# Twelve adaptive dots taken out of the second block and put into the attention steps and ahead of the reloaded input

## The diff under test

Eight single dots are put into attention steps (after the step's own work), and two dual entries (four dots) ahead of the wait for the reloaded input. `ADA_LAT` rises from 42 to 54, so twelve blocks leave the ring and are loaded by GpSimd's queue instead. In `ADA_SEQ` the last eight single blocks of layer 0 come before its second sixteen dual blocks. `ADA_AT` loses the twelve dots: seven in the second block's first projections, five in the even output projection. The last chunk of the output projection (`w_out3`) takes six entries, of which four are single, in place of four dual ones.

```diff
 ADA_SEQ = [(0, _k, True) for _k in range(16)] + [(0, _k, False) for _k in range(32, 40)]
-ADA_SEQ += [(0, _k, True) for _k in range(16, 32)] + [(0, _k, False) for _k in range(40, 48)]
+ADA_SEQ += [(0, _k, False) for _k in range(40, 48)] + [(0, _k, True) for _k in range(16, 32)]
 ADA_SEQ += [(1, _k, False) for _k in range(48)]
...
 ADA_FIRST = {"in": 8, "in_x0": 4, "in_x1": 2, "conv": 2, "rope0": 1, "rope1": 3, "rope2": 4,
-             "w_out0": 4, "w_out1": 4, "w_out2": 4, "w_out3": 4, "search": 2}
+             "x_again": 2, "w_out0": 4, "w_out1": 4, "w_out2": 4, "w_out3": 6, "search": 2}
...
-ADA_PLACE += [("early", "xc", "xn0", "xn1")[_n % 4] for _n in range(18)]
+ADA_PLACE += [("early", "xc")[_n % 2] for _n in range(8)]
+ADA_PLACE += [("xn0", "xn1", "early", "xc")[_n % 4] for _n in range(20)] + ["early", "xc"]
+
+ADA_STEPS = (3, 6, 8, 10, 12, 14, 16, 18)
...
-ADA_AT["l_q", 0] = (0, 0, 0, 2)
+ADA_AT["l_q", 0] = (0, 0, 0, 0)
 for _step in (("l_q", 1), ("l_k", 0), ("l_k", 1)):
-    ADA_AT[_step] = (1, 1, 1, 0)
+    ADA_AT[_step] = (0, 1, 0, 1) if _step[1] else (0, 1, 0, 0)
 ADA_AT["l_v", 0] = ADA_AT["l_v", 1] = (1, 1, 1, 1)
-ADA_AT["l_g", 0] = (3,)
+ADA_AT["l_g", 0] = (2,)
...
-    ADA_AT["w_even", _c] = ((0, 0, 1, 1), (1, 1, 1, 1), (1, 1, 1, 0), (1, 1, 1, 0))[_c]
+    ADA_AT["w_even", _c] = ((0, 0, 0, 1), (0, 1, 0, 1), (0, 1, 0, 1), (0, 1, 0, 1))[_c]
...
-                    rows = COND1 if n < ADA_LAT else [COND_LAT[(n >= 68) + (n >= 80)]]
+                    rows = COND1 if n < ADA_LAT else [COND_LAT[(n >= 73) + (n >= 80)]]
...
                     m = TS(MIX[:, 8 + h, tt * P:(tt + 1) * P], bank(("pv", i))[:, 0:P], column("attn_g", h), None, ALU.mult)
                     give(m, ("pv", i))
-
+                if step in ADA_STEPS:
+                    ada_dots(1)
+
+            ada_dots(ADA_FIRST["x_again"])
             for tt in range(TT):
                 dve.wait_ge(sem(f"x_loaded{tt}"), 32)
```

## The computation

```python
def first_block(x, ...):
    h = rms_norm(x, mix_norm_g);  proj = h @ w_in            # 2048 -> 2880
    attn = mla_group(...)          # 8 heads, causal, blocks of 128 queries
    rec = rglru_group(...)         # convolution, gates, linear scan
    mixed = concat([rms_norm(attn, ...), rms_norm(rec, ...)])
    x = x + mixed @ w_out
    return x + peer_ffn(rms_norm(x, ffn_norm_g), ...)  # top 16 of 16384 experts a head, rows gathered

def ada_params(cond, w, b):        # w is 2048 x 6144: three vectors of 2048
    mod = silu(cond) @ w + b
    return split(mod, 3)

def second_block(x, c, ctx, c_ctx, ada_w, ...):
    for layer in range(2):
        sh_l, sc_l, g_l = ada_params(c, ada_w[layer], ada_b[layer])
        sh_c, sc_c, g_c = ada_params(c_ctx, ada_w[layer], ada_b[layer])
        xm_l = x_lat * (1.0 + sc_l) + sh_l
        xm_c = x_ctx * (1.0 + sc_c) + sh_c
        # layer 0: projections, mLSTM scan, pooling, w_out_even; layer 1: gated spatial mixer, w_out_odd
        x_lat = layer_norm(ALPHA * x_lat + g_l * (y_l @ w_out[layer]), ...)
    return x_lat
```

## Baseline

| | |
|---|---|
| median of three runs | 2618.11 us |
| profiled execution | 2618.13 us, span 2616.3 us |
| TensorE busy | 2164.5 us (83%) |
| VectorE busy | 2060.7 us (79%) |
| ScalarE busy | 679.9 us (26%) |
| GpSimd busy | 1131.0 us (43%) |
| chain that ended last, by engine | PE 46%, DMA 18%, DVE 16%, POOL 12%, issue 7% |
| mean DMA rate | 323 GB/s |

### Its profile

One profiled execution on the slowest core, in us unless ns is written; L12 is line 12 of the kernel. 1 busy time (PEld: TensorE's weight loads), 2 busy tenths in 40 slices (PEclk: granted clock), 3 DMA queues, 4 the chain that ended last, 5 costly groups with the idle time before them and its releaser, 6 DMA issues.

```text
span 2616.3 us, 23133 instructions
## 1 busy us (share of the span) xinstructions
PE 2164.5 (83%) x8406; PEld 1472.8 (56%) x8406; DVE 2060.7 (79%) x2582; ACT 679.9 (26%) x1149; POOL 1131.0 (43%) x641
## 2 busy tenths in 40 slices
PE   8999999896004666778787888799999999999997
PEld 5877558655001222344443333379778887788886
DVE  6886797988997997687886777789865689777666
ACT  2054110100000000332540000133524444544343
POOL 0000003555586678767887776730255640000000
PEclk9999999898557888888779989899999999999999
DMA  9663879999999999999999999978843458777552
GB/s 377 263 263 129 331 290 375 387 421 422 407 422 421 397 408 420 420 417 407 359 310 404 393 387 370 386 290 310 321 188 129 172 204 349 292 293 289 192 202 104
DMA packets 126977, 845.16 MB, mean 323 GB/s; under 512 B 22507, under 2 KB 23019, under 8 KB 25195
## 3 DMA queue, kind: packets, MB, share of 16 engines
q0 software_dynamic: 79776, 513.13, 49.1%
q1 hardware_dynamic: 43344, 308.04, 30.9%
q10 hardware_dynamic: 3744, 22.52, 2.2%
HBM read 909.36 MB, written 2.10 MB: 348 GB/s over the span
## 4 chain that ended last, share of the span: by engine, by line
PE 46%; DMA 18%; DVE 16%; POOL 12%; issue 7%; ACT 1%; DVEq 0%; POOLq 0%; ACTq 0%; SPq 0%
PE psum L903 23%; DMA W<-in_peer_v,HT 7%; PE psum L1021 4%; DMA W<-in_peer_u,W 4%; POOL W L785 4%; POOL W L783 4%; DVE W L2450 3%; PE psum L859 3%; PE psum L1186 3%; PE psum L835 3%; POOL early_rows L783 3%; DMA early_rows<-in_peer_v,HT 3%; DVE early_rows L2450 2%; DMA early_rows<-in_peer_u,W 2%; DVE X L2592 2%
## 5 line engine op out<-in xcount | busy, mean ns | idle before, releaser
L1186 PE MATMUL psum<-W,HT 128*128 128x512 f32 x536 | 299.2, 711 | 311.0 <-ACT HT L1683 175.5
L903 PE MATMUL psum<-split,hi 128*128 128x512 f32 x1664 | 514.7, 390 | 3.1 <-DVE split L2102 3.1
L2450 DVE CUSTOM_DVE_ANT_0 W<-W,XN 128x2048 f32<-128x2048 f32 x148 | 335.1, 2290 | 73.3 <-DMA W<-in_peer_u,W 70.9
L1476 ACT ACTIVATE split<-ring 128x1024 fp32r<-128x1024 f32 x272 | 282.6, 1057 | 409.1 <-PE psum L903 290.3
L1186 PEld LDWEIGHTS psum<-W,HT 128*128 128x128 f32 x536 | 117.5, 228 | 479.9 <-issue 471.8
L785 POOL DMA_INDIRECT W<-in_peer_v,HT x173 | 317.3, 1834 | 91.4 <-issue 49.0
L903 PEld LDWEIGHTS psum<-split,hi 128*128 128x128 f32 x1664 | 311.6, 188 | 68.7 <-issue 3.2
L2102 DVE TENSOR_TENSOR split<-ring,split 128x1024 fp32r<-128x1024 f32 x206 | 247.0, 1224 | 124.1 <-ACT split L1476 123.1
L783 POOL DMA_INDIRECT W<-in_peer_u,W x148 | 249.2, 1684 | 179.4 <-DVE W L2450 71.1
L2592 DVE SCALAR_TENSOR_TENSOR X<-W,X 128x2048 f32<-128x2048 f32 x106 | 251.7, 2375 | 67.6 <-DMA W<-in_peer_v,HT 64.8
L2450 DVE CUSTOM_DVE_ANT_0 early_rows<-early_rows,XN 128x2048 f32<-128x2048 f32 x108 | 244.6, 2290 | 50.4 <-DMA early_rows<-in_peer_u,W 49.3
(11 more groups left out here) (409 smaller groups left out, 3582.6 us busy)
## 6 DMA issues: line engine op xcount, KB each, us to landing
ring<-in_ada SPq DMA_DIRECT2D x54, 1024.0 KB, 5.9
ring<-in_odd SPq DMA_DIRECT2D x48, 1024.0 KB, 6.0
ring<-in_peer_v SPq DMA_DIRECT2D x24, 1024.0 KB, 9.4
XN<-in_ada POOLq DMA_DIRECT2D x19, 1024.0 KB, 7.0
ring<-in_w_out SPq DMA_DIRECT2D x16, 1024.0 KB, 6.4
ring<-in_pq SPq DMA_DIRECT2D x16, 1024.0 KB, 9.6
ring<-in_c_v SPq DMA_DIRECT2D x16, 1024.0 KB, 9.5
ring<-in_c_k SPq DMA_DIRECT2D x16, 1024.0 KB, 7.3
```

Source lines behind the costliest of these rows:

```text
L903: m = nc.tensor.matmul(dst, lhs, rhs, start=(k == 0 and b == 0 and not (features and i % 2)), stop=(k == KD - 1 and b == 2 and not (featur ...
L1186: m = nc.tensor.matmul(o[0][c], DIAG[n % DIAGS], row[:, 512 * c:512 * c + 512], start=(n == 0), stop=False)
L1476: A(split[:, 2048 * (n % PIECES):2048 * (n % PIECES) + 1024], ring[:, at:at + 1024], ACT.Copy)\
L2450: V.tensor_tensor_reduce(out=row, in0=row, in1=xn3[:, tt, :], scale=1.0, scalar=0.0, op0=ALU.mult, op1=ALU.add, accum_out=PACT[:, c:c + 1])\
```

## On the chip

Run time stayed within half a per cent, up by 0.31%.

The changed kernel takes 2625.50 us (median of 20 runs, 2620.62 to 2632.39) against 2617.22 us (median of 20): the ratio is 1.0031, with a 95% interval of 1.0023 to 1.0039, so the kernel became about 8 us slower. The profiled execution took 2622.89 us.

A forecast was written before the change was run, and what follows sets the result against it. TensorE was taken as the chain in attention, and most second-block dots as running under matmuls. The sum, -4.5 us there and +2 us in attention, about -2.5 us, gave 2615 us, 2607 to 2622 eight times in ten.

The forecast's parts named there:

- a time within 0.2% as the likeliest case: Whole kernel: time within 0.2% of the kernel before, chance 0.56; faster by over 0.2% had 0.27, slower 0.17.
- lateness at the reload: Before the reloaded input: VectorE enters the projection perhaps 3 to 4 us late, costing little beside TensorE's 5.18 us of other work.
- The way to slower that the prediction named: Attention steps: dots delay scores and diagonals by 2.28 us; eight cost 8 us or more, ending near 2623 us; slower: 0.17.
- Filling an idle wait: Before the reloaded input: four dots of 9.1 us fill the 8.91 us in which VectorE idles.
- Attention: Attention steps: one dot in every second step nearly fits VectorE's idle time; attention ends about 2 us later.
- The second block: Second block: twelve dots fewer free 27 us of VectorE, but only 4 to 5 of TensorE's 7.7 us waits come back.

## Afterwards

### Why the prediction was wrong

The forecast was 2615 us, 2607 to 2622, with a time within 0.2% as the likeliest case; the change made the kernel slower, 2625.50 us against 2617.22.

**The main cause is that the change moves loads of adaptive weights into the stretch where the input is loaded again, so that the input lands late.** Before, VectorE went on 9.57 us after the input was asked for; in the changed kernel it took 16.67 us, with transfers at 423 GB/s between 275 and 305 us instead of 387 and then 288. TensorE therefore waited 4.13 us for the first finished columns of the output projection, and ran behind that wait at 1.2 instead of 2.4 GHz for some microseconds, which cost another 2.43 us. With every dot of the change in place but ten of its loads left out, the wait and the lower clock were gone and the kernel took 2617.59 us against 2618.01 before, a ratio of 1.0000; the whole change has 1.0031. So the loads are worth about 0.3%, 8 us, and the dots cost no more than what the second block gives back. The input is not the only transfer that was late: an adaptive block landed at 295.15 us, 0.55 us after VectorE would have used it. With the later adaptive loads held back until the input was in, VectorE waited 9.6 us for such a block instead, and the kernel took 2633.27 us.

**The step that failed** was the one on lateness at the reload: VectorE would enter the projection perhaps 3 to 4 us late, and this would cost little, since TensorE has 5.18 us of other work before it transposes the last features. Both halves were wrong. VectorE was 9.9 us late: 2.83 us because attention ended later, which delays TensorE as much, and 7.10 us because the input took 16.67 us instead of 9.57. Only the dots' own loads were thought of, and not what they would do to the 2 MB of the input in the same stretch. And the slack was read at the last transposes, while the first ones came earlier: before the change VectorE's add of the first chunk ended at 305.35 us and the transposes started at 308.91 us, so only 3.56 us were free there. VectorE's chain from the input to that add takes 25.32 us before and 25.96 us after (280.03 to 305.35, and 289.96 to 315.92), so a late input reached it undiminished: 7.10 us, and 0.64 us by which the chain was longer, less the free 3.56 us, give 4.18 us, and TensorE waited 4.13. The dots alone fit into the slack: with ten of the loads left out VectorE went on 11.85 us after the input was asked for, 2.28 us later than before, and TensorE did not wait. The matmuls of the later chunks left no time in which TensorE could catch up: the end of the projection was 9.5 us late.

The way to slower that the prediction named, eight dots costing 8 us or more in the attention steps together with their late loads, ends near 2623 us, close to what was measured, but not for its reason: attention ended 2.83 us later, and with all the dots and ten loads fewer nothing was lost.

**Filling an idle wait was only half free.** The prediction put four dots of 9.1 us into 8.91 us in which VectorE idled for the input, and they took 9.2 us there. But the wait was a transfer, and the filling needed transfers of its own. With the dots ahead of the reload alone, and none in attention, the kernel was 0.25% slower; with the attention dots alone, 0.27%. The second case shows it best: VectorE idled 14.1 us for the input and TensorE still waited 3.91 us. By these runs the costs do not add up, because either half alone puts the landing at about 17 us (17.08 and 17.14).

**The size fits a shared ceiling.** At 423 GB/s a block of 1024 KB takes 2.48 us. The kernel before has two adaptive blocks asked for shortly before the input. The changed one has those two and three more between 268.57 and 276.17 us: the estimate from these two numbers is 9.57 + 3 x 2.48 = 17.0 us, and 16.67 to 17.14 were measured in the four kernels with so many added around the input. With the later adaptive loads held back, so that one was added, it is 12.05 by the estimate, and 12.26 or a little less was measured. This close a fit is partly luck: the count was made after the measurements and leaves out blocks asked for later while the input was still under way (at 282.36 us, for example), and with only the two blocks around it the same input took 9.39 to 10.55 us in three traces. The Trainium skill, "DMA: Bandwidth & Descriptors", section "Queues, rings and completion order", states that each DMA engine takes turns between the queues that have work. The runs agree: with two loads moved away that stood behind the input in its own queue it still took 16.87 us, while three more blocks on GpSimd's queue had made it 7 us later.

**Attention was nearly right.** It was forecast to end about 2 us later; the output projection started 2.83 us later. TensorE waited 2.5 us there in two waits, in every kernel with the dots in attention.

**The second block gave back about half of what was forecast.** That most of the 27 us of VectorE time would be off the path was right. Of the 7.7 us that TensorE waits for VectorE's low halves of the weights, 4 to 5 were forecast to come back; in the changed kernel these waits fell to 5.7 us, another wait, behind the even output projection, grew from 7.1 to 8.5 us, and the time from the second block's first multiplication on the latent part to the end became 2.4 us shorter (886.85 to 884.49 us). The kernel before with those twelve blocks left out altogether took 2614.47 us against 2617.34: about 3 us, with an interval from nothing to 4.7.

The sum that the traces give is thus 2.83 for attention, 4.13 + 2.43 for the wait and the clock, less 2.4 for the second block: some 7 us. The measured 8 us has an interval of 6 to 10 us, so the rest is not told apart from nothing. The two profiled executions lie only 4.8 us apart, because the expert rows, which the change does not touch, took 1321.16 instead of 1323.63 us, from the first row's multiplication to the second block's first on the latent part; over the traces of all these kernels they vary between 1321 and 1326 us.

### What to carry to other kernels

When an engine idles for a transfer, work that is put into the idle time should bring no transfers of its own into the same stretch; look at the DMA share and GB/s of the stretch before looking at the engine's idle time (here 0.95 and 387 GB/s were already in use). Slack for a late engine is read at the first place where another engine needs its result, not at the last, and a wait there can cost more than itself (here 4.13 us of waiting and 2.43 us at the lower clock). Work that runs under saturated matmuls is worth moving only for as much as the matmul engine waits for it (here 27 us of dots for 2.4 us).

### What the runs showed of the hardware

- A 2 MB load on one queue took 16.67 to 17.14 us instead of 9.57 with three more 1 MB blocks on another queue around it, 2.4 to 2.5 us for each block, while the transfers stood at 423 to 427 GB/s; whether 2 MB stood behind it on its own queue made no difference (16.67 against 16.87 us).
- The Trainium skill, "DMA: Bandwidth & Descriptors", section "Where 436 GB/s comes from", puts the ceiling of the 16 ports into the on-chip memory SBUF at 435 GB/s. The stretches here showed 419 to 427 GB/s, below it. The same section of the Trainium skill says that for loads from the chip's main memory (HBM) the side of that memory binds, at about 358 GB/s. These runs on one core differ: 419 to 427 GB/s were measured.
- Behind one wait of 4.13 us TensorE's granted clock was 0.50 (1.2 GHz) between 316 and 320 us, and 1.00 (2.4 GHz) in the stretch from 322 us on; behind the two waits of 1.3 us in attention it stayed at 1.00. In the five kernels with a wait of 3.7 us or more at that place, the same matmuls took 1.8 to 3.1 us longer behind it.
